# A reordered ScalarE queue in a fused attention and scan stage, with the first block's queries and keys loaded one stage earlier

## The chip, the cores and the metric

The kernel runs on one core of a Trainium2 chip. The metric is the device time of one execution in microseconds, the median of repeated runs. A profile of one execution gives the span from the first to the last instruction and what each engine did in it.

## The reference

One step of a hybrid diffusion backbone over 256 prompt tokens and 4096 grid tokens (64 rows of 64), width 1024. A normalised, modulated input goes through one input projection of 3616 columns. Four groups of 256 columns are then mixed: neighbourhood attention (A), a gated short convolution (B), a Fourier mix (C) and a gated linear attention in both directions (D). Each is gated, and one output projection adds them to the input. The attention, cut to what matters:

```python
# 4 heads of 64; every query sees 8 x 16 neighbours (with a bias table) and 512 context keys
s_lat = einsum('bhrqd,bhrikd->bhrqik', qg, kg) + bias      # -inf outside the 16 columns
s_ctx = einsum('bhrqd,bhcd->bhrqc', qg, ck)
p = softmax(concatenate([s_lat, s_ctx], -1))
o = p_lat @ vg + p_ctx @ cv
# beside it, group D: chunks of 64 tokens, forward and backward, with a running state
state = decay * state + k_end.T @ v ; o = (causal q_dec @ k_inv.T) @ v + q_dec @ state
```

## The kernel before

The kernel is a row of stages with a barrier of all engines between them: `modulation_stage`, `projection_stage` twice (pass 0 writes queries, keys, values and what the scan needs to HBM; pass 1 does the columns of the Fourier and convolution groups), `attention_scan_stage`, `fourier_stage`, `output_stage`. Every engine runs its own instruction list in order and waits on counting semaphores.

**The projection pass.** It goes over 34 tiles of 128 tokens, 32 of the grid and two of the prompt. SyncE's list holds the loads: in the turn of tile t it issues the rows of tile t+3 (`load_rows`, used by ScalarE's `square`) and the transposed rows of tile t+2 (`load_turned`, used by VectorE's `norm`), and then waits for the results of tile t and sends them. The first two tiles and the last are written out, the others are a loop. VectorE normalises tile t+1 while TensorE multiplies tile t, which it does in three groups of columns; the factor for the norm comes from a small product after the first group.

**The attention stage.** The grid is cut into 8 blocks of 8 rows (the last block goes first, then 0 to 6), each into 4 tiles of 8 x 16 = 128 queries, so 32 tiles, and two prompt tiles follow. A tile has four heads; tile i, head h is unit v = 4 i + h. `query_tiles` yields the tiles, the middle ones from a loop. Buffers alternate by the parity of the head (`s_sb`, `p_t`, `ps_w`, `ps_c`, `neg_m`, `r_total`), of the tile (`q_t`, `v_win`, `scan`, `kv`, `o_sb`) or of the block (`k_dup`, `k_low`, `q_blk`). For each unit u the work goes so:

- TensorE, `turn(u)`: four transposes of the window probabilities into `ps_t[0]`, four of the context probabilities into `ps_t[1]`; it needs `exp_done`, counted by the context exponential of u. Then `scores(u+2)`: window and context scores into `ps_w` and `ps_c`. Then `values(u)`: 32 small products of `p_t` with the values, into `ps_o`. It waits for both copies of `ps_t`, for `o_done` >= v+1, and in head 0 for the tile's loads and for `od_done`. Then in three of the four heads a piece of group D's scan (`scan_scores`, `scan_updates`, `scan_out`).
- VectorE: the row's sum and reciprocal, the copy of `ps_t[0]`, `maxima(u+2)` (maximum of the context scores, window scores plus bias with their maximum, the negative maximum, which counts `max_done`), and the scan's mask and updates.
- ScalarE, in turn u: the copy of `ps_t[1]` into `p_t`, in head 0 the scan's copy `copy_scan(i-1)` (counts `od_done`), `exps(u+2)` with a window exponential (L1176) and a context exponential (L1177), and `scale_out(u)` (L1187): the output times the reciprocal into `o_sb`, counting `o_done`. `o_done` starts at 1, so `o_done` >= v+1 means that the scalings of all units before v are done.

```python
            def values(tile, h):          # TensorE
                pe.wait_ge(t0_sb, v + 2)
                pe.wait_ge(o_done, v + 1)
```

SyncE's list in tile i: the values, scan and `kv` loads of tile i+1 once tile i-1's products are done; in column tile 0 the queries of the next block, in 1 and 2 its keys; in the first two blocks bias loads; then a wait for the fourth `scale_out` of tile i (`o_done` >= 4 i + 5), the store of `o_sb` to `ya`, the scan's output of tile i-1. At the stage's start it issues the first block's queries (6 loads) and keys (6), the bias, the values, `scan` and `kv`, the state and two more bias sets. ScalarE's own queue loads the context keys and values at the same time.

Of the kernel before, what the change touches and what calls it, by code (L numbers as in the profile page):

```python
# [18 lines left out]
F32 = mybir.dt.float32  # L19
# [258 lines left out]
def token_tiles(eng, first, apart):  # L278

    grid = N_GRID // P
    for t in range(first):
        yield t, t % 2, 0
    with eng.Fori(first // 2, (grid - apart) // 2) as n:
        for s in range(2):
            yield n * 2 + s, s, 0
    for t in range(grid - apart, LAST + 1):
        yield t, t % 2, kind(t)


def projection_stage(nc, io, keep, which):

# [9 lines left out]
    with stage(nc) as (ctx, new_sem):  # L305
# [57 lines left out]
        else:  # L363
# [10 lines left out]
            ps_g = ps("ps_g", [P, 2, 2, P])  # L374
            u_done, u_mm, u_sb, dft_mm, dft_sb, hg_done, rows_done, zero_out = (
                sem(n) for n in ("u_done", "u_mm", "u_sb", "dft_mm", "dft_sb", "hg_done", "rows_done", "zero_out"))
        block = ctx.enter_context(nc.Block())
        FIRST = 2
        SENDS = 9 * 16
# [10 lines left out]
        def _(sp):  # L390
# [19 lines left out]
            def send_gla(t):  # L410
# [5 lines left out]
                for d, apart, at in ((0, 512, 1024), (1, 520, 512)):  # L416
                    to = io["scan"][d, bass.ds(t, 1)].rearrange("a k n -> (a k) n")
                    for h in range(2):
# [4 lines left out]
                sp.dma_start(io["kv"][:, bass.ds(tok, P), 0:W_GRP].rearrange("d s c -> s d c"),  # L423
                             ke_rows.rearrange("s (d c) -> s d c", d=2)).then_inc(gla_sent, 16)

            for t, s, j in token_tiles(sp, FIRST, 4):
                tok = t * P
                if which == 0:
                    ahead(sp, (t - 1) * P * (2 * W_GRP * 4), (t - 1) * (HD * SCAN_W * 4), tok * (2 * W_GRP * 4))
# [31 lines left out]
            if which == 0:  # L461
                send_gla(LAST)
                sp.wait_ge(gla_sent, SENDS * (LAST + 1))
                for s in range(2):
                    sp.wait_ge(t_sent[s], 16 * (LAST + 2))
                    sp.wait_ge(rows_sent[s], 16 + 48 * (LAST // 2 + 1))
                sp.wait_ge(cache_out, 64)
            else:
                for s in range(2):
                    sp.wait_ge(t_sent[s], 16 * (LAST // 2 + 2))  # L470
                    sp.wait_ge(rows_sent[s], 16 + 32 * (LAST // 2 + 1))
                sp.wait_ge(zero_out, 48)

        @block.gpsimd
        def _(pool):
# [386 lines left out]
        yield 32 + c, 8, None, c, 0  # L862


def attention_scan_stage(nc, io, keep):

# [19 lines left out]
    with stage(nc) as (ctx, new_sem):  # L888
# [2 lines left out]
        two = lambda name, shape, dt=F32: [sb(f"{name}{s}", shape, dt) for s in range(2)]  # L891
        psum = lambda name: ctx.enter_context(nc.psum_tensor("a_" + name, [P, 512], F32))

        k_dup = two("k_dup", [P, NH, BK], F32R)
        k_low = two("k_low", [P, NH * BK], F32R)
        q_blk = two("q_blk", [P, NH, BQ], F32R)
        q_t = two("q_t", [P, NH, P], F32R)
        q_d = two("q_d", [P, NH, P], F32R)
        ck_f = sb("ck_f", [P, NH, PAST])
# [50 lines left out]
        def next_tile(i, jb, b, c, kb):  # L950
# [8 lines left out]
                return i + 1, jb + 1, None, 0, 1 - kb  # L959
            return i + 1, jb + 1, jb, 0, 1 - kb  # L960

        def units_ahead(tile, h):

            if h < 2:
                return tile, h + 2
            nxt = next_tile(*tile)
            return (nxt, h - 2) if nxt else (None, None)

        @block.sync
        def _(sp):  # L970
# [46 lines left out]
                    sp.dma_start(bias[q * QB_C:(q + 1) * QB_C, e, :, at:at + WIN_H * WIN_KC],  # L1017
                                 io["btab"][e, :, :, first - r + WIN_H - 1:first - r + 2 * WIN_H - 1, :].rearrange("h q r x -> q h (r x)")).then_inc(bias_in[e], 16)

            load_queries(0, BLOCKS - 1, 0)  # L1020
            load_keys(0, BLOCKS - 1, 0, range(2))
            sp.wait_ge(bias_clear, 1)
            load_bias(0, BLOCKS - 1)
            load_values(0, BLOCKS - 1, 0)
# [133 lines left out]
        def _(act):  # L1158
# [6 lines left out]
            act.wait_ge(ck_in, 32)  # L1165
            act.activation(ck_dup[:, :, :], ck_f[:, :, :], ACT.Copy).then_inc(ck_hi_done, 1)

            def exps(tile, h):
                i, jb, b, c, kb = tile
                p = h % 2  # L1170
                act.wait_ge(max_done, 4 * i + h + 1)
                if b is None:
                    act.activation(s_sb[p][:, 0:N_PROMPT], ps_c[p][:, 0:N_PROMPT], ACT.Exp, bias=neg_m[:, p:p + 1],
                                   accum_out=total[:, p:p + 1]).then_inc(exp_done, 1)
                else:
                    act.activation(s_sb[p][:, 0:N_WIN], s_sb[p][:, 0:N_WIN], ACT.Exp, bias=neg_m[:, p:p + 1], accum_out=sums[:, p, 0:1])  # L1176
                    act.activation(s_sb[p][:, WIN_P:], ps_c[p][:, :], ACT.Exp, bias=neg_m[:, p:p + 1],  # L1177
                                   accum_out=sums[:, p, 1:2]).then_inc(exp_done, 1)

# [14 lines left out]
                act.activation(od_sb[s][:, :, :].rearrange("t d n -> t (d n)"), ps_g[:, :], ACT.Copy).then_inc(od_done, 1)  # L1194

            first = (0, 0, BLOCKS - 1, 0, 0)
            exps(first, 0)
            exps(first, 1)
            for tile in query_tiles(act):
                i, jb, b, c, kb = tile  # L1200
                for h in range(NH):
                    v = 4 * i + h
                    if b is not None:
                        act.wait_ge(t_done, 2 * v + 2)
                        act.activation(p_t[h % 2][:, WIN_P:], ps_t[1][:, :], ACT.Copy).then_inc(t1_sb, 1)
                    if h == 0 and (not isinstance(i, int) or i):
                        copy_scan(i - 1, 1 - c % 2)
                    ahead_tile, ahead_h = units_ahead(tile, h)
                    if ahead_tile:
                        exps(ahead_tile, ahead_h)  # L1210
                    scale_out(tile, h)
            copy_scan(LAST_STEP, LAST_STEP % 2)

        @block.tensor
# [558 lines left out]
def build(nc, io):  # L1773

    with ExitStack() as ctx:
        sb = lambda name, shape: ctx.enter_context(nc.sbuf_tensor(name, shape, F32))
        keep = {"ident": sb("ident", [P, P]), "mod": sb("mod", [P, 2, K8, 2])}
        modulation_stage(nc, io, keep)
        projection_stage(nc, io, keep, 0)
        projection_stage(nc, io, keep, 1)  # L1780
        attention_scan_stage(nc, io, keep)
        fourier_stage(nc, io, keep)
        output_stage(nc, io, keep)

# [55 lines left out]
```

## Time and profile before

| | us |
|---|---|
| median of 3 runs (lowest, highest) | 2887.41 (2885.74, 2889.26) |
| the profiled execution's own time | 2884.65 |
| its span, first to last instruction | 2882.9 |
| attention stage, first instruction to the last values of the prompt tiles | 1630.8 to about 2300 |
| busy in the span: TensorE, VectorE, ScalarE, GpSimd | 2549.0, 1261.2, 971.1, 795.0 |

Times in the rows are microseconds from the span's start, and mean durations in the groups are nanoseconds. PE is TensorE's matrix work, ACT ScalarE, DVE VectorE, POOL GpSimd, SPq the list of transfers that SyncE issues (the time there is that of the issue, not of the transfer). L1267 is line 1267 of the kernel before.

### The profile page before, as it was taken

What the parts mean: (1) busy time and instruction counts of PE and PEld (TensorE: products, weight loads), DVE (VectorE), ACT (ScalarE), POOL (GpSimd) and SP (SyncE); (2) the same over time, 40 slices, a digit from 0 to 9 for tenths busy, and PEclk for the clock granted to TensorE, in tenths of its full rate; (3) what the DMA queues carried; (4) which work ended last, traced back from release to release, by engine and by line L of the source; (5) the groups of instructions that cost most, each with busy time, mean ns of one, the idle gap of its engine ahead of it and who ended that gap; (6) DMA issues with size and microseconds to landing.
All of it is one profiled execution on the core that took longest, in us unless ns stands there. A gap on an engine that the chain in (4) does not pass through costs nothing. (4 is left out here: it accounts for less than half of the span.)

```text
span 2882.9 us, 53072 instructions
## 1 busy us (share of the span) xinstructions
PE 2549.0 (88%) x18772; PEld 2050.2 (71%) x18772; DVE 1261.2 (44%) x2644; ACT 971.1 (34%) x1991; POOL 795.0 (28%) x1273
## 2 busy tenths in 40 slices
PE   3899999999999689999999577888888754899999
PEld 1688888888888578888888456666666622688887
DVE  2534434343443243333333145665666511666665
ACT  2444444444444332222222134544545411211110
POOL 2223333332333200000000134434444300444442
PEclk8999999999999889999999789999999978899999
DMA  7433333333333342222222488876777599666664
GB/s 286 139 108 113 116 121 102 117 120 106 115 115 104 112 168 100 95 95 95 95 95 88 108 175 182 180 163 157 167 164 167 122 282 245 219 205 206 206 205 143
DMA packets 286657, 425.19 MB, mean 147 GB/s; under 512 B 45045, under 2 KB 203029, under 8 KB 282795
## 3 DMA queue, kind: packets, MB, share of 16 engines
q1 hardware_dynamic: 273132, 389.25, 47.3%
q10 hardware_dynamic: 12831, 32.85, 3.3%
q8 instruction: 93, 1.52, 0.2%
q0 software_dynamic: 544, 1.09, 0.2%
q14 instruction: 57, 0.47, 0.1%
HBM read 288.74 MB, written 134.34 MB: 147 GB/s over the span
## 5 line engine op out<-in xcount | busy, mean ns | idle before, releaser
L258 PE MATMUL p_ps_m<-p_w_hi,p_h_hi 128*128 128x512 f32 x1904 | 771.1, 405 | 20.3 <-DVE p_h_lo L768 19.5
L259 PE MATMUL p_ps_m<-p_w_lo,p_h_hi 128*128 128x512 f32 x1904 | 750.7, 394 | 0.0
L260 PE MATMUL p_ps_m<-p_w_hi,p_h_lo 128*128 128x512 f32 x1904 | 749.1, 393 | 0.0
L258 PEld LDWEIGHTS p_ps_m<-p_w_hi,p_h_hi 128*128 128x128 f32 x1904 | 359.2, 189 | 99.5 <-issue 20.3
L260 PEld LDWEIGHTS p_ps_m<-p_w_hi,p_h_lo 128*128 128x128 f32 x1904 | 358.8, 188 | 80.5
L259 PEld LDWEIGHTS p_ps_m<-p_w_lo,p_h_hi 128*128 128x128 f32 x1904 | 359.5, 189 | 72.6
L258 PE MATMUL o_ps_y<-o_w_hi,o_y_hi 128*128 128x512 f32 x544 | 218.4, 401 | 9.7 <-DVE o_y_lo L1744 9.7
L259 PE MATMUL o_ps_y<-o_w_lo,o_y_hi 128*128 128x512 f32 x544 | 218.2, 401 | 0.0
L260 PE MATMUL o_ps_y<-o_w_hi,o_y_lo 128*128 128x512 f32 x544 | 214.5, 394 | 0.0
L1267 PE MATMUL a_ps_o<-a_v_win,a_p_t 128*64 128x64 f32 x2112 | 94.2, 230 | 100.8 <-DMA a_kv<-s_kv 39.8
L1267 PEld LDWEIGHTS a_ps_o<-a_v_win,a_p_t 128*64 128x64 f32 x2112 | 77.1, 140 | 138.6 <-issue 89.9
L501 POOL TENSOR_TENSOR p_ve<-p_ss,p_eps 128x1 f32<-128x1 f32 x68 | 12.8, 189 | 563.6 <-ACT p_xr L565 563.6
L759 DVE TENSOR_TENSOR p_xt<-p_xt,p_ps_r 128x1024 f32<-128x1024 f32 x68 | 82.7, 1216 | 193.3 <-PE p_ps_r L668 193.3
L1176 ACT ACTIVATE a_s_sb<-a_s_sb,a_neg_m 128x480 f32<-128x480 f32 x128 | 89.0, 696 | 227.2 <-DVE a_neg_m L1349 227.2
L541 POOL TENSOR_TENSOR p_la<-p_la,p_cum 128x512 f32<-128x512 f32 x34 | 43.8, 1287 | 426.8 <-ACT p_cum L578 426.8
L762 DVE TENSOR_SCALAR p_xt<-p_xt,mod 128x128 f32<-128x128 f32 x544 | 146.0, 344 | 2.5
L258 PEld LDWEIGHTS o_ps_y<-o_w_hi,o_y_hi 128*128 128x128 f32 x544 | 102.9, 189 | 35.2 <-issue 10.0
L768 DVE TENSOR_TENSOR p_h_lo<-p_xt,p_h_hi 128x1024 fp32r<-128x1024 f32 x68 | 83.3, 1226 | 98.7 <-ACT p_h_hi L570 98.7
L1670 ACT ACTIVATE o_y_hi<-o_ps_t 128x512 fp32r<-128x512 f32 x68 | 36.9, 594 | 258.9 <-PE o_ps_t L1699 258.9
L1132 POOL TENSOR_TENSOR a_kv<-a_s_at,a_ones 64x256 f32<-64x256 f32 x68 | 49.2, 724 | 258.4 <-DMA a_kv<-s_kv 129.5
L260 PEld LDWEIGHTS o_ps_y<-o_w_hi,o_y_lo 128*128 128x128 f32 x544 | 102.8, 189 | 24.5
L259 PEld LDWEIGHTS o_ps_y<-o_w_lo,o_y_hi 128*128 128x128 f32 x544 | 103.0, 189 | 22.3
(202 smaller groups left out, 4469.7 us busy)
## 6 DMA issues: line engine op xcount, KB each, us to landing
p_xr<-in_x_sample SPq DMA_DIRECT2D x64, 512.0 KB, 3.9
p_xt<-in_x_sample_t SPq DMA_DIRECT2D x64, 512.0 KB, 4.6
a_scan<-s_scan SPq DMA_DIRECT2D x68, 258.0 KB, 5.6
s_scan<-p_w_raw SPq DMA_DIRECT2D x136, 128.0 KB, 2.4
a_kv<-s_kv SPq DMA_DIRECT2D x68, 256.0 KB, 6.3
a_v_win<-s_p SPq DMA_DIRECT2D x132, 128.0 KB
o_x<-in_x_sample SPq DMA_DIRECT2D x32, 512.0 KB, 4.9
out_y_sample<-o_y ACTq DMA_DIRECT2D x32, 512.0 KB, 4.4
```

What stands on the lines that cost most here:

```text
L258: pe.matmul(out, left_hi(k), right_hi(k), start=(k == 0), stop=False)
L259: pe.matmul(out, left_hi(k), right_lo(k), start=False, stop=False)
L260: last = pe.matmul(out, left_lo(k), right_hi(k), start=False, stop=(k == K8 - 1))
L501: pool.tensor_tensor(ve[s][:, :], ss[s][:, :], eps[:, 0:1], ALU.add).then_inc(ve_done, 1)
L541: pool.tensor_tensor(la[:, :, :], la[:, :, :], cum[:, :, :], ALU.subtract).then_inc(la_done, 1)
L759: dve.tensor_tensor(xt[s][:, :, :], xt[s][:, :, :], ps_r[:, s, :].unsqueeze(1).broadcast_to([P, K8, P]), ALU.mult).then_inc(normed, 1)
L762: last = dve.tensor_scalar(xt[s][:, k, :], xt[s][:, k, :], keep["mod"][:, 1, k, j:j + 1], keep["mod"][:, 0, k, j:j + 1], ALU.mult, ALU.add)
L768: dve.tensor_tensor(h_lo[s][:, :, :], xt[s][:, :, :], h_hi[s][:, :, :], ALU.subtract).then_inc(lo_done, 1)
L1132: pool.tensor_tensor(kv[d][s][here(d), c, W_GRP:], state[here(d), :], ones[here(d), 0:2, :].rearrange("k a b -> k (a b)"), ALU.mult).then_ ...
L1176: act.activation(s_sb[p][:, 0:N_WIN], s_sb[p][:, 0:N_WIN], ACT.Exp, bias=neg_m[:, p:p + 1], accum_out=sums[:, p, 0:1])
L1267: last = pe.matmul(ps_o[z * HD:z * HD + HD, at:at + HD], p_t[p][:, m * P + z * HD:m * P + z * HD + HD], val, start=(n == 0), stop=(n == le ...
L1670: act.activation(y_hi[s][:, 4 * b:4 * b + 4, :], ps_t[b][:, :, :], ACT.Copy).then_inc(hi_done, 1)
```

## The change

In the attention stage ScalarE's turn u is put in another order. `exps` is split into `exp_window` (with the wait for `max_done`) and `exp_context` (which counts `exp_done`). The turn now is: the copy of `ps_t[1]` for u, the context exponential of u+1, `scale_out` of u-1, in head 0 `copy_scan`, the window exponential of u+2. The last `scale_out` stands behind the loop. The lists of the other engines and all their waits are as before.

The buffers number 0 of `k_dup`, `k_low` and `q_blk` are now allocated before the second projection pass and live on through the attention stage. SyncE issues the twelve loads of the first block's queries and keys in the second projection pass, at the top of its turn of tile 1; the attention stage only sets the two semaphores to what these loads would have counted.

```diff
@@ projection_stage, SyncE
+            def load_early():
+                b = ROWS // QB_R - 1
+                low_keys = early["k_low"][0:HD, :].rearrange("k (h t) -> k h t", h=NH)
+                low_q = early["k_low"][HD:P, 0:NH * QB_R * GRID_W].rearrange("k (h t) -> k h t", h=NH)
+                queries = slice(b * QB_R * GRID_W, (b + 1) * QB_R * GRID_W)
+                keys = slice(row_base(b) * GRID_W, (row_base(b) + WIN_KR) * GRID_W)
+                for h in range(2):
+                    half = slice(h * HD, h * HD + HD)
+                    for to, name, p, at in ((early["q_blk"][0:HD], "qk_hi", 0, queries), (low_q, "qk_hi", 0, queries), (early["q_blk"][HD:P], "qk_lo", 0, queries),
+                                            (early["k_dup"][0:HD], "qk_hi", 2, keys), (early["k_dup"][HD:P], "qk_hi", 2, keys), (low_keys, "qk_lo", 2, keys)):
+                        sp.dma_start(to[:, h::2, :].bitcast(F32), io[name][p:p + 2, half, at].rearrange("p k t -> k p t")).then_inc(early_in, 16)
+
             for t, s, j in token_tiles(sp, FIRST, 4):
+                if early and isinstance(t, int) and t == 1:
+                    load_early()
...
                 sp.wait_ge(zero_out, 48)
+                sp.wait_ge(early_in, 12 * 16)
@@ attention_scan_stage
-        k_dup = two("k_dup", [P, NH, BK], F32R)
-        k_low = two("k_low", [P, NH * BK], F32R)
-        q_blk = two("q_blk", [P, NH, BQ], F32R)
+        k_dup = [early["k_dup"], sb("k_dup1", [P, NH, BK], F32R)]
+        k_low = [early["k_low"], sb("k_low1", [P, NH * BK], F32R)]
+        q_blk = [early["q_blk"], sb("q_blk1", [P, NH, BQ], F32R)]
...
+        def unit_before(tile, h):
+            i, jb, b, c, kb = tile
+            return (tile, h - 1) if h else ((i - 1, jb, b, (c + 3) % 4, kb), NH - 1)
+
+        def unit_after(tile, h):
+            return (tile, h + 1) if h + 1 < NH else (next_tile(*tile), 0)
@@ SyncE
-            load_queries(0, BLOCKS - 1, 0)
-            load_keys(0, BLOCKS - 1, 0, range(2))
+            sp.sem_inc(q_in[0], 96)
+            sp.sem_inc(k_in[0], 96)
@@ ScalarE
             first = (0, 0, BLOCKS - 1, 0, 0)
-            exps(first, 0)
-            exps(first, 1)
+            exp_window(first, 0)
+            exp_context(first, 0)
+            exp_window(first, 1)
             for tile in query_tiles(act):
...
                         act.wait_ge(t_done, 2 * v + 2)
                         act.activation(p_t[h % 2][:, WIN_P:], ps_t[1][:, :], ACT.Copy).then_inc(t1_sb, 1)
+                    next_one, next_h = unit_after(tile, h)
+                    if next_one:
+                        exp_context(next_one, next_h)
+                    if not isinstance(i, int) or v:
+                        scale_out(*unit_before(tile, h))
                     if h == 0 and (not isinstance(i, int) or i):
                         copy_scan(i - 1, 1 - c % 2)
                     ahead_tile, ahead_h = units_ahead(tile, h)
                     if ahead_tile:
-                        exps(ahead_tile, ahead_h)
-                    scale_out(tile, h)
+                        exp_window(ahead_tile, ahead_h)
+            scale_out((LAST_STEP, BLOCKS, None, 1, 0), NH - 1)
             copy_scan(LAST_STEP, LAST_STEP % 2)
```

## Rows read from the trace of the kernel before

**Rows 1.** Stretches: length, busy time by engine, clock, DMA share, GB/s.

```profile
1630.00:1666.00 36.00, 3.73 (x8) 1.57 (x8) 5.40 (x10) 4.80 (x7) 9.50 (x17) 0.50 0.96 203
2000.00:2150.00 150.00, 125.50 (x2180) 101.47 (x2179) 93.43 (x258) 76.08 (x203) 59.96 (x112) 0.98 0.73 168
```

**Rows 2.** Groups by line, TensorE, 1694 to 2278: busy, mean, idle before, releasers.

```profile
L1267 PE MATMUL a_ps_o<-a_v_win,a_p_t 128*64 128x64 f32 x1984 | 87.4, 230 | 84.9 <-DMA a_kv<-s_kv 31.8 <-ACT a_p_t L1205 29.1 <-DVE a_p_t L1390 15.9
```

**Rows 3.** Timeline of one tile, TensorE: start, duration, engine, line; idle before.

```profile
2136.15 0.66 PE L1241 MATMUL a_ps_t<-ident,a_s_sb 128*128 128x128 f32 x4
...
2138.47 0.69 PE L1267 MATMUL a_ps_o<-a_v_win,a_p_t 128*64 128x64 f32 x16 [0.34 <-ACT a_od_sb L1194]
2140.63 0.66 PE L1241 MATMUL a_ps_t<-ident,a_s_sb 128*128 128x128 f32 x4
...
2143.11 0.69 PE L1267 MATMUL a_ps_o<-a_v_win,a_p_t 128*64 128x64 f32 x16 [0.50 <-DVE a_p_t L1390]
2145.27 0.65 PE L1241 MATMUL a_ps_t<-ident,a_s_sb 128*128 128x128 f32 x4
...
2147.18 0.69 PE L1267 MATMUL a_ps_o<-a_v_win,a_p_t 128*64 128x64 f32 x16
2148.26 0.66 PE L1241 MATMUL a_ps_t<-ident,a_s_sb 128*128 128x128 f32 x4
...
2151.20 0.69 PE L1267 MATMUL a_ps_o<-a_v_win,a_p_t 128*64 128x64 f32 x16 [0.96 <-ACT a_p_t L1205]
2153.21 0.65 PE L1241 MATMUL a_ps_t<-ident,a_s_sb 128*128 128x128 f32 x4
```

**Rows 4.** Timeline of the same tile, ScalarE.

```profile
2136.19 0.30 ACT L1187 ACTIVATE a_o_sb<-a_ps_o,a_r_total 128x64 f32<-128x64 f32 x1
2137.28 0.60 ACT L1205 ACTIVATE a_p_t<-a_ps_t 128x512 f32<-128x512 f32 x1 [0.79 <-PE a_ps_t L1246]
2137.77 0.59 ACT L1194 ACTIVATE a_od_sb<-a_ps_g 128x512 f32<-128x512 f32 x1
...
2149.60 0.67 ACT L1177 ACTIVATE a_s_sb<-a_ps_c,a_neg_m 128x512 f32<-128x512 f32 x1
...
2150.27 0.30 ACT L1187 ACTIVATE a_o_sb<-a_ps_o,a_r_total 128x64 f32<-128x64 f32 x1
2150.46 0.59 ACT L1205 ACTIVATE a_p_t<-a_ps_t 128x512 f32<-128x512 f32 x1
```

**Rows 5.** Timeline, TensorE: first transposes of tile 1 and of the first prompt tile.

```profile
1693.96 0.66 PE L1241 MATMUL a_ps_t<-ident,a_s_sb 128*128 128x128 f32 x4
...
2277.65 0.44 PE L1241 MATMUL a_ps_t<-ident,a_s_sb 128*128 128x128 f32 x2
```

**Rows 6.** Two lines' instructions: the `v_win` issues (ns), the `kv` loads' landing (us).

```profile
L1001 SPq DMA_DIRECT2D a_v_win<-s_p x128: 529/624/7320, 1645.7 to 2248.4; - x128
...
DMA to landing us min/median/max: 4.1/6.3/13.1
```

**Rows 7.** Timeline of the attention stage's start.

```profile
1630.81 0.70 SPq L985 DMA_DIRECT2D a_q_blk<-s_qk_hi  x1
...
1638.88 6.73 SPq L1017 DMA_DIRECT2D a_bias<-s_btab  x8
...
1641.71 2.29 DVE L1332 TENSOR_TENSOR a_ck_low<-a_ck_f,a_ck_dup 64x2048 fp32r<-64x2048 f32 x1 [15.30 <-ACT a_ck_dup L1166]
1645.65 15.16 SPq L1001 DMA_DIRECT2D a_v_win<-s_p  x4
...
1664.48 0.60 SPq L1009 DMA_DIRECT2D a_kv<-s_kv  x1
...
1677.53 1.12 PE L1267 MATMUL a_ps_o<-a_v_win,a_p_t 128*64 128x64 f32 x16 [7.98 <-DMA a_kv<-s_kv]
```

**Rows 8.** Timeline of the second projection pass: a load of SyncE, a norm of VectorE.

```profile
1042.08 0.33 SPq L392 DMA_DIRECT2D p_xr<-in_x_sample  x1
...
1063.17 1.22 DVE L759 TENSOR_TENSOR p_xt<-p_xt,p_ps_r 128x1024 f32<-128x1024 f32 x1 [5.05 <-PE p_ps_r L668]
```

More of the change, by code:

```diff
@@ L289, in token_tiles, with projection_stage @@
         yield t, t % 2, kind(t)
-def projection_stage(nc, io, keep, which):
+def projection_stage(nc, io, keep, which, early=None):
     blocks = [(QA, 1024), (AF, 2 * RANK), (QD, 1024)] if which == 0 else [(UC, 512), (BB, 1024)]
@@ L376, in projection_stage @@
                 sem(n) for n in ("u_done", "u_mm", "u_sb", "dft_mm", "dft_sb", "hg_done", "rows_done", "zero_out"))
+            early_in = sem("early_in")
         block = ctx.enter_context(nc.Block())
@@ L862, in query_tiles, with attention_scan_stage @@
         yield 32 + c, 8, None, c, 0
-def attention_scan_stage(nc, io, keep):
+def attention_scan_stage(nc, io, keep, early):
     PT = N_PROMPT // P
@@ L1166, in _, with exp_window @@
             act.activation(ck_dup[:, :, :], ck_f[:, :, :], ACT.Copy).then_inc(ck_hi_done, 1)
-            def exps(tile, h):
+            def exp_window(tile, h):
                 i, jb, b, c, kb = tile
@@ L1171, in exps, with exp_context @@
                 act.wait_ge(max_done, 4 * i + h + 1)
+                if b is not None:
+                    act.activation(s_sb[p][:, 0:N_WIN], s_sb[p][:, 0:N_WIN], ACT.Exp, bias=neg_m[:, p:p + 1], accum_out=sums[:, p, 0:1])
+            def exp_context(tile, h):
+                i, jb, b, c, kb = tile
+                p = h % 2
                 if b is None:
@@ L1175, in exps @@
                 else:
-                    act.activation(s_sb[p][:, 0:N_WIN], s_sb[p][:, 0:N_WIN], ACT.Exp, bias=neg_m[:, p:p + 1], accum_out=sums[:, p, 0:1])
                     act.activation(s_sb[p][:, WIN_P:], ps_c[p][:, :], ACT.Exp, bias=neg_m[:, p:p + 1],
@@ L1779, in build @@
         projection_stage(nc, io, keep, 0)
-        projection_stage(nc, io, keep, 1)
-        attention_scan_stage(nc, io, keep)
+        with ExitStack() as inner:
+            first = lambda name, cols: inner.enter_context(nc.sbuf_tensor(name, [P, NH, cols], F32R))
+            early = {"k_dup": first("k_dup0", WIN_KR * GRID_W), "q_blk": first("q_blk0", QB_R * GRID_W),
+                     "k_low": inner.enter_context(nc.sbuf_tensor("k_low0", [P, NH * WIN_KR * GRID_W], F32R))}
+            projection_stage(nc, io, keep, 1, early)
+            attention_scan_stage(nc, io, keep, early)
         fourier_stage(nc, io, keep)
```

## The prediction

> **What bounds the kernel now.** The change touches the attention stage and one transfer ahead of it, so I first read the stretches of the stage by engine and clock, then the group of matmuls that carries TensorE's idle time there, then one undisturbed tile instruction by instruction on TensorE and ScalarE, then the stage's first loads.
>
> The stretches show two regimes. While the stage starts, TensorE works 3.73 of 36 us and the DMA engines are busy at 0.96 of their time with 203 GB/s: the start is bound by transfers. In the middle TensorE is busy 125.5 of 150 us at a granted clock of 0.98 [rows 1]. There its idle time stands almost whole before one group, the first value products of a unit (a unit is one head of one tile): 84.9 us, ended by a late `kv` load (31.8 us), by ScalarE's copy of the transposed probabilities (29.1) or by VectorE's (15.9) [rows 2].
>
> One tile without a late load takes 2153.21 - 2136.15 = 17.06 us. From the first transpose of a unit to its first value product its four units take 2.32, 2.48, 1.91 and 2.94 us, 9.65 in all; the rest is TensorE's own work [rows 3]. Only the fourth waits for ScalarE's ordinary copy: its transposes start at 2148.26, the copy at 2150.46, because ScalarE was still in the two exponentials and the scaling queued ahead of it [rows 4]. The 31 tiles from 1693.96 to 2277.65 take 583.69 us [rows 5], 18.83 each, so 31 x (18.83 - 17.06) = 54.8 us lie above the undisturbed tile; late loads, and what follows them, are most of that.
>
> **Part one: the order on ScalarE.** Nothing is added; each unit u still has one copy, two exponentials and one scaling. Before, ScalarE's turn u ran copy(u), both exponentials of u+2, scaling(u). Now it runs copy(u), the context exponential of u+1, scaling(u-1), and at h=0 the scan's copy, then the window exponential of u+2. What goes is the fourth unit's late copy. What comes is a wait: TensorE starts `values(u)` only when `o_done` has counted scaling(u-1), and scaling(u-1) now stands behind copy(u) and an exponential. Behind the waiting `values` on TensorE are the scan's products and the next unit's transposes, so everything is later.
>
> The new distance from a unit's first transpose to its values, from rows: the copy starts 2137.28 - 2136.15 = 1.13 us after it, the next ScalarE instruction 0.49 later (2137.28 to 2137.77), the context exponential and its accumulator read hold ScalarE 0.67 (2149.60 to 2150.27), the scaling lasts 0.30, and some 0.11 passes until TensorE starts (copy's end 2138.36 to values 2138.47) [rows 3, 4]. That is 2.70 us. In unit 0 the scan's copy follows: 0.19 (2150.27 to 2150.46) after the scaling's start, 0.59 long, so 1.13 + 0.49 + 0.67 + 0.19 + 0.59 + 0.11 = 3.18, say 3.2. The four units now take 3.20 + 2.70 + 2.70 + 2.70 = 11.30 instead of 9.65: +1.65 us a tile, +51 us over 31 tiles. The units lose 0.88, 0.22 and 0.79 and the fourth gains 0.24.
>
> I cost three things at nothing. The window exponential still starts when VectorE's maximum is there: in the tile shown the context exponential of that pair started 4.3 us after unit 2's first transpose (2145.27 to 2149.60), the window one before it some 0.7 earlier, and ScalarE is free at 2.6, or 3.1 in unit 0. The context exponential of u+1 ends about 2.3 us after the first transpose of u, before TensorE needs it. The two prompt tiles have no copy.
>
> Some of the 51 us is given back by late loads: TensorE waits for them less when it comes later itself. But SyncE sends a tile's result when the fourth scaling is counted and only then issues the next loads. That scaling ended 0.34 us into the next tile (2136.19 + 0.30) [rows 4] and will end 2.6 in: issue is 2.26 us later, need is 1.65 + 0.88 = 2.53 later. So a late load gains only 0.27 us directly. It gains up to 1.65 more where the issue of the `v_win` loads was stalled by a full queue: four of them take 2.5 us by the median of 624 ns, one alone up to 7.32 [rows 6], and a longer tile gives the queue time to drain. For about 16 late tiles (the waits of [rows 2] at some 2 us each) that is 4 to 31 us; I take 1.0 us each, 16 us. Part one: +51 - 16 = **+35 us**, bounds +20 and +47.
>
> **Part two: queries and keys early.** Six loads of 64 x 2 x 512 and six of 64 x 2 x 960 four-byte words, 4.5 MB, leave the start of the attention stage. SyncE issued them from 1630.81 to 1638.88, 8.07 us, ahead of the bias, value and scan loads; then the four value loads took 15.16 us to issue (2.5 at the median), so SyncE's list runs 8.07 + 8 to 12.7 = 16 to 21 us earlier. The first `kv` landed 12.5 us after its issue (1665.08 to 1677.53) against a median of 6.3, worth up to 6 more. The other bound is the low part of the context keys, ready at 1641.71 + 2.29 = 1644.0, which allows 16 us at the first scores [rows 6, 7]. The later loads of the first tiles move with SyncE's list. The first values, which ended this start at 1677.53, come 16 to 27 us earlier; I take **-22**, what 4.5 MB cost at 203 GB/s.
> The Trainium skill (DMA: Bandwidth & Descriptors, Specifications) limits one core to about 358 GB/s from HBM. An estimate by that page is 12.6 us for these bytes, and the sum would then be +22 us in all. The trace held 203 GB/s with the engines 0.96 busy, and I go by the trace.
>
> The twelve issues now stand in the projection pass, ahead of SyncE's loads of its tiles 3 and 4. Those were issued from 1042.08 and the first is wanted by VectorE's normalisation at 1063.17 [rows 8]: 21.1 us. With 22.3 us of transfer ahead and 6.3 to land it comes at 1070.7, 7.5 us late for VectorE. I take 0, since VectorE prepares a tile ahead: TensorE still has two of three column groups of the tile in hand as cover. Without that cover it costs 7.5.
>
> **Sum.** +35 - 22 + 0 = +13 us. The profiled execution took 2884.65 us and would take 2897.7; the median of the runs shown is 2.8 above it, so I predict 2900 us.
>
> **Rivals.**
> *The late loads hide the longer units (faster).* If a tile is set by `kv` landing rather than by TensorE's chain, the 54.8 us above the undisturbed tile absorb the new wait. All absorbed, the stage takes 31 x 18.71 = 580 us against 583.7, and with -22 the time is 2887.4 - 26 = 2861. It decides from a give-back of 51 - 22 + 6 = 35 us, 2.2 per late tile. For it: 31.8 us of named waits. Against it: the loads are issued 2.26 later, which nearly cancels. Chance 0.19.
> *The start does not shrink.* If the bias, value and scan loads set the first values by themselves, only SyncE's 8 us go: 35 - 8 = +27, 2914. Against it: 12 of 15.16 us of stall and 0.96 busy engines. Chance 0.11.
> *The projection stalls.* The loads of tiles 3 and 4 wait out the early ones and TensorE waits: +7.5 more, 2907. Chance 0.05.
> The Trainium skill (DMA: Bandwidth & Descriptors, Queues, rings and completion order) says that an engine consumes one ring's descriptors in order, which is the order this rival needs; no row of the kernel before has these loads one behind the other.
> *The clock falls.* If the added 0.8 us gaps cost TensorE its full clock, each tile loses about as much as one after a long wait, some 1.5 us: 31 x 1.5 = +46, 2946. Against it: 0.98 granted over 150 us with waits of up to 1 us in every tile [rows 1, 3]. Chance 0.03.
>
> **Numbers.** The forecast has 0.62. Its own range is +20 - 27 = -7 to +47 - 16 + 7.5 = +38.5, so 2880 to 2926. Some 0.2% (5.8 us) is what a measurement of this kernel tells from no change. Of the 0.62 I put 0.46 above it, 0.15 inside it and 0.01 below. The first rival puts 0.16 below and 0.03 inside; the other three (0.19) are slower. So faster 0.17, same 0.18, slower 0.65. The 80% range goes from inside the first rival, 2876, to 2922.
>
> **What the next profile shows.** Right: value products wait for ScalarE's scaling into `o_sb`, not for its copy, in every unit; unit distances of 3.2, 2.7, 2.7, 2.7; a mean tile of (583.7 + 35) / 31 = 20.0 us; the first values some 22 us after the stage's start instead of 47; the projection's normalisation of tile 3 late, its TensorE not. Wrong: a mean tile under 19.3, which would mean that late loads gave back over 35 us; first values later than 35 us into the stage; a TensorE gap in the projection's fourth tile; a granted clock under 0.95 in the middle.

## The result and the profile after

The changed kernel takes 2902.44 us (median of 5 runs, 2896.79 to 2905.7), the kernel before beside it 2887.41 (5 runs, 2885.67 to 2889.35). The ratio is 1.0052, with a 95% interval of 1.0037 to 1.0066: slower by 15 us, against a forecast of 2900. One of the six executions of the kernel that has the early loads alone (see the experiments) took 9273.78 us at a granted clock of 0.45 and stands in no ratio. The profiled execution of the changed kernel took 2905.7 with a span of 2904.0, 21.1 more than the span of before. In the changed kernel L1277 and L1282 are the transposes, L1303 the value products, L1236 ScalarE's copy, L1198 and L1207 the window and context exponentials, L1217 the scaling, L1224 the scan's copy.

Two stretches of the changed kernel, the start of the attention stage and its middle, with the columns of [rows 1]:

```profile
1636.50:1672.50 36.00, 15.36 (x150) 11.16 (x152) 11.40 (x25) 9.75 (x19) 15.79 (x29) 0.55 0.88 167
2000.00:2150.00 150.00, 117.07 (x2027) 95.02 (x2029) 87.51 (x242) 71.82 (x189) 55.03 (x103) 0.98 0.71 161
```

In the first 36 us TensorE now works 15.4 us instead of 3.7. In the middle it works 117.1 of 150 instead of 125.5, at the same granted clock of 0.98: every engine does less per microsecond there, so the chain between them has become longer, or it waits more for loads. The group that carried the idle time before [rows 2] says which link, TensorE over the 31 tiles:

```profile
L1303 PE MATMUL a_ps_o<-a_v_win,a_p_t 128*64 128x64 f32 x1984 | 87.7, 230 | 125.1 <-ACT a_o_sb L1217 68.2 <-ACT a_od_sb L1224 28.6 <-DMA a_kv<-s_kv 25.9
```

It waits 125.1 us instead of 84.9, and the releasers are new: ScalarE's scaling (68.2) and the scan's copy that follows it in head 0 (28.6), where ScalarE's and VectorE's copies of the probabilities stood before. One undisturbed tile on TensorE, to set beside [rows 3]:

```profile
2146.72 0.66 PE L1277 MATMUL a_ps_t<-ident,a_s_sb 128*128 128x128 f32 x4
...
2149.91 0.69 PE L1303 MATMUL a_ps_o<-a_v_win,a_p_t 128*64 128x64 f32 x16 [1.21 <-ACT a_od_sb L1224]
...
2152.07 0.66 PE L1277 MATMUL a_ps_t<-ident,a_s_sb 128*128 128x128 f32 x4
...
2154.92 0.69 PE L1303 MATMUL a_ps_o<-a_v_win,a_p_t 128*64 128x64 f32 x16 [0.88 <-ACT a_o_sb L1217]
...
2157.08 0.66 PE L1277 MATMUL a_ps_t<-ident,a_s_sb 128*128 128x128 f32 x4
...
2159.78 0.69 PE L1303 MATMUL a_ps_o<-a_v_win,a_p_t 128*64 128x64 f32 x16 [0.72 <-ACT a_o_sb L1217]
...
2160.86 0.66 PE L1277 MATMUL a_ps_t<-ident,a_s_sb 128*128 128x128 f32 x4
...
2163.56 0.69 PE L1303 MATMUL a_ps_o<-a_v_win,a_p_t 128*64 128x64 f32 x16 [0.72 <-ACT a_o_sb L1217]
...
2165.58 0.66 PE L1277 MATMUL a_ps_t<-ident,a_s_sb 128*128 128x128 f32 x4
```

From the first transposes to the value products the four units take 3.19, 2.85, 2.70 and 2.70 us, and the tile 18.86 instead of 17.06. Before, TensorE waited in three of the four units, each time for another engine's late copy; now it waits in all four, and for ScalarE alone. ScalarE in the third unit of that tile, as [rows 4] for before:

```profile
2158.21 0.60 ACT L1236 ACTIVATE a_p_t<-a_ps_t 128x512 f32<-128x512 f32 x1 [1.46 <-PE a_ps_t L1282]
2158.71 0.68 ACT L1207 ACTIVATE a_s_sb<-a_ps_c,a_neg_m 128x512 f32<-128x512 f32 x1
2159.28 0.20 ACT L1207 ACTIVATION_READ_ACCUMULATOR a_s_sb<-a_ps_c,a_neg_m 128x1 f32 x1
2159.37 0.31 ACT L1217 ACTIVATE a_o_sb<-a_ps_o,a_r_total 128x64 f32<-128x64 f32 x1
```

ScalarE idles 1.46 us, takes the copy at 2158.21, then the exponential that nobody needs yet, and only then the scaling of the unit before, whose input had long been there. The values start 0.41 after the scaling's start, at 2159.78. In the idle 1.46 us the scaling would have had its place; what it costs there is tried below.

The start of the stage, as [rows 7]:

```profile
1636.53 1.70 POOL L1111 MEMSET a_bias<- 128x1920 f32 x1 [55.16 <-POOLq L81]
1638.26 3.69 SPq L1042 DMA_DIRECT2D a_bias<-s_btab  x8
1641.99 3.92 SPq L1026 DMA_DIRECT2D a_v_win<-s_p  x4
1646.23 2.29 DVE L1368 TENSOR_TENSOR a_ck_low<-a_ck_f,a_ck_dup 64x2048 fp32r<-64x2048 f32 x1 [14.16 <-ACT a_ck_dup L1191]
1648.62 0.74 PE L1266 MATMUL a_ps_w<-k_dup,a_q_t 128*128 128x480 f32 x1 [17.24 <-DVE a_ck_low L1368]
...
1650.08 0.60 SPq L1034 DMA_DIRECT2D a_kv<-s_kv  x1
...
1663.49 1.12 PE L1303 MATMUL a_ps_o<-a_v_win,a_p_t 128*64 128x64 f32 x16 [5.90 <-DMA a_kv<-s_kv]
```

The four value loads are issued in 3.92 us instead of 15.16, the last `kv` 13.55 us after the stage's first instruction instead of 33.67, and the first values come 26.96 after it instead of 46.72. The scores now wait for the low part of the context keys (L1368). Before, they waited for the queries' and keys' loads:

```profile
1660.32 0.74 PE L1230 MATMUL a_ps_w<-a_k_dup,a_q_t 128*128 128x480 f32 x1 [34.61 <-DMA a_k_low<-s_qk_lo]
```

The first values still wait for `kv`, as before.

First transposes of tile 1 and of the first prompt tile, as [rows 5]:

```profile
1681.42 0.66 PE L1277 MATMUL a_ps_t<-ident,a_s_sb 128*128 128x128 f32 x4
...
2299.55 0.44 PE L1277 MATMUL a_ps_t<-ident,a_s_sb 128*128 128x128 f32 x2
```

The 31 tiles take 618.13 us instead of 583.69, 19.94 each.

The second projection pass, where the twelve early issues stand, as [rows 8]:

```profile
1046.66 0.69 SPq L437 DMA_DIRECT2D q_blk<-s_qk_hi  x1
...
1055.32 0.59 SPq L393 DMA_DIRECT2D p_xr<-in_x_sample  x1
...
1072.30 1.06 ACT L581 ACTIVATE p_xr<-p_xr 128x1024 f32<-128x1024 f32 x1 [9.67 <-DMA p_xr<-in_x_sample]
1073.35 0.36 ACT L660 ACTIVATE p_u_tok<-p_ps_m 128x256 f32<-128x256 f32 x1
...
1073.54 1.22 DVE L775 TENSOR_TENSOR p_xt<-p_xt,p_ps_r 128x1024 f32<-128x1024 f32 x1 [10.86 <-DMA p_xt<-in_x_sample_t]
```

What needs the two loads behind the early ones starts 17 and 17.6 us after their issue. VectorE's norm waits 10.86 us for one of them, ScalarE's square (L581) 9.67 for the other, and with the square `u_tok` (L660) behind it. TensorE waits for `u_tok` twice in the pass, by the list of its waits (microseconds in all, times, the longest):

```profile
PE p_ps_u L748 <- ACT p_u_tok L660: 3.7, 2, 3.1
```

The longer of the two waits ends at 1035.85, ahead of the first early issue, so it is not theirs (before, there was one of 1.0 in the same place). Theirs is the other:

```profile
1073.77 0.44 PE L748 MATMUL p_ps_u<-ident,p_u_tok 128*128 128x128 f32 x2 [0.61 <-ACT p_u_tok L660]
```

From one issue of `s_g` to the next, the tile there takes 19.1 us (1062.65 to 1081.75), where the same tile took 17.98 before (1058.09 to 1076.07).

**Where the span's 21.1 us are.** The 31 tiles +34.4 (618.13 - 583.69); from the stage's first instruction to tile 1's transposes -18.3 (44.89 against 63.15); the projection from the early loads to the stage +1.1; the tail -0.8. The remaining +4.6 lie ahead of the early loads, in work that the change doesn't touch; 2.1 of it is the longer wait for `u_tok` at 1035.85, and why it is longer is open.

### The profile page after: what moved, and what is told of

Same layout as the page of the kernel before. It is cut to its first block and busy times, and to the rows that moved or that the text cites. A ratio compares the mean times of both kernels' runs of the same rounds, so it can differ in the third digit from the quotient of the medians.

```text
span 2904.0 us, 53072 instructions
## 1 busy us (share of the span) xinstructions
PE 2558.7 (88%) x18772; PEld 2058.2 (71%) x18772; DVE 1263.5 (44%) x2644; ACT 973.8 (34%) x1991; POOL 794.2 (27%) x1273
## 5 line engine op out<-in xcount | busy, mean ns | idle before, releaser
L258 PEld LDWEIGHTS p_ps_m<-p_w_hi,p_h_hi 128*128 128x128 f32 x1904 | 359.7, 189 | 100.1 <-issue 20.5
L1303 PE MATMUL a_ps_o<-a_v_win,a_p_t 128*64 128x64 f32 x2112 | 95.4, 232 | 138.8 <-ACT a_o_sb L1217 70.5
L1303 PEld LDWEIGHTS a_ps_o<-a_v_win,a_p_t 128*64 128x64 f32 x2112 | 79.7, 142 | 177.6 <-issue 130.9
L1236 ACT ACTIVATE a_p_t<-a_ps_t 128x512 f32<-128x512 f32 x128 | 76.4, 597 | 212.4 <-PE a_ps_t L1282 212.4
L1198 ACT ACTIVATE a_s_sb<-a_s_sb,a_neg_m 128x480 f32<-128x480 f32 x128 | 89.1, 696 | 133.1 <-DVE a_neg_m L1385 133.1
```

The lines of the kernel that those rows point to most:

```text
L258: pe.matmul(out, left_hi(k), right_hi(k), start=(k == 0), stop=False)
L1303: last = pe.matmul(ps_o[z * HD:z * HD + HD, at:at + HD], p_t[p][:, m * P + z * HD:m * P + z * HD + HD], val, start=(n == 0), stop=(n == le ...
```

## The experiments

Each kernel ran beside the kernel before on the same chip. The readings from their traces, with the two kernels of the case; "floor" is a tile in which no load is late, "mean" that of the 31 tiles, both from first transposes to first transposes. The ratio comes from the executions of both kernels on one chip, where the kernel before had medians of 2887.34 to 2888.32 us; it is not the quotient of two medians of the table. Floors and means are from one execution each:

| kernel | time, us | ratio to before (95%) | floor | mean | mean - floor |
|---|---|---|---|---|---|
| before | 2887.41 | 1 | 17.06 | 18.83 | 1.77 |
| changed | 2902.44 | 1.0052 (1.0037 to 1.0066) | 18.86 | 19.94 | 1.08 |
| order only | 2926.34 | 1.0133 (1.0112 to 1.0153) | 18.87 | 20.02 | 1.15 |
| early loads only | 2872.52 | 0.9935 (0.9916 to 0.9954) | 17.05 | 19.04 | 1.99 |
| scaling before the exponential | 2877.43 | 0.9955 (0.9937 to 0.9972) | 16.55 | 19.23 | 2.68 |
| scaling first | 2866.41 | 0.9918 (0.9902 to 0.9934) | 16.38 | 18.91 | 2.53 |
| changed, loads before the store | 2880.91 | 0.9971 (0.996 to 0.9981) | 18.85 | 19.23 | 0.38 |
| scaling first, loads before the store | 2840.77 | 0.9836 (0.9823 to 0.9849) | 16.38 | 18.02 | 1.64 |
| the same, scan's output a turn earlier | 2837.69 | 0.9823 (0.9799 to 0.9848) | 16.38 | 18.04 | 1.66 |

How far a mean can be trusted shows in two kernels with the same lists in this stage: the changed kernel's 31 tiles took 618.13 us and those of the last experiment, where only the place of the early loads differs, 622.79, so two executions can differ by 0.15 us a tile.

The theory: the order on ScalarE costs the time, because the wait for `o_done` ahead of the values counts a scaling that was put behind an exponential; the early loads give back part. The rivals: it isn't the order but the loads in their new place, or the deferral of the scaling by a unit as such.

### The two parts alone

The order only: the twelve loads go back to the stage's start.

```diff
-            sp.sem_inc(q_in[0], 96)
-            sp.sem_inc(k_in[0], 96)
+            load_queries(0, BLOCKS - 1, 0)
+            load_keys(0, BLOCKS - 1, 0, range(2))
```

> Only the new order on ScalarE; queries and keys are loaded where they were before. Theory (the scaling behind an exponential sets the value products): undisturbed tiles take 18.7 to 18.9 us as in the changed kernel, unit distances 3.2, 2.85, 2.7, 2.7, mean tile near 20.0, so about +35 us: 2918 to 2926 us. Rival (the order costs little, and the tiles of the changed kernel are long because the early start moved their loads): under 2895 us and a mean tile under 19.2.

The early loads only: ScalarE's turn is that of the kernel before.

```diff
-                    if next_one:
-                        exp_context(next_one, next_h)
-                    if not isinstance(i, int) or v:
-                        scale_out(*unit_before(tile, h))
...
-                        exp_window(ahead_tile, ahead_h)
-            scale_out((LAST_STEP, BLOCKS, None, 1, 0), NH - 1)
+                        exps(ahead_tile, ahead_h)
+                    scale_out(tile, h)
```

> Only the early loads of the first block's queries and keys; ScalarE in the order of before. Theory (the two parts add up): undisturbed tiles of 17.06 us, the first value products some 27 us after the stage's start instead of 47, about -18 us in all: 2866 to 2873 us. Rival (what the start saves is lost in the projection pass or in later waits for loads): 2880 us or more.

The first took 2926.34 us against 2888.32 beside it, +38.0, just above what was expected; the second 2872.52, -15.8, inside it. The value products of the first, over 1690 to 2290:

```profile
L1287 PE MATMUL a_ps_o<-a_v_win,a_p_t 128*64 128x64 f32 x1920 | 83.9, 229 | 119.8 <-ACT a_o_sb L1201 64.4 <-DMA a_kv<-s_kv 26.6 <-ACT a_od_sb L1208 26.2
```

and of the second:

```profile
L1283 PE MATMUL a_ps_o<-a_v_win,a_p_t 128*64 128x64 f32 x1992 | 90.1, 233 | 95.8 <-DMA a_kv<-s_kv 39.7 <-ACT a_p_t L1221 28.7 <-DVE a_p_t L1406 16.7
```

The waits for the scaling (`o_sb`) and for the scan's copy behind it (`od_sb`) come with the order, and in the same amounts as in the changed kernel; without it the releasers are those of [rows 2]. The parts add: 38.0 - 15.8 = +22, and by the bounds of the two intervals +8 to +31, which holds the measured +15. The order is the loss, the early loads are the gain, and the loads are not what slows the tiles. In the second's trace the start saves 20.5 us up to tile 1's transposes (42.68 against 63.15), and the 31 tiles take 590.09 us, 6.4 more than before: with the old order too some of the start's gain is lost to later loads, though two executions of the same lists can differ by 4.7 (618.13 and 622.79).

### Deferring the scaling, or queueing it behind the exponential

The rival that remains: that the scaling comes a unit later at all. Two kernels keep it deferred, and the split exponentials and the early loads too, and change only where it stands in the turn. In the first, scaling and scan's copy come ahead of the context exponential:

```diff
-                    next_one, next_h = unit_after(tile, h)
-                    if next_one:
-                        exp_context(next_one, next_h)
                     if not isinstance(i, int) or v:
                         scale_out(*unit_before(tile, h))
                     if h == 0 and (not isinstance(i, int) or i):
                         copy_scan(i - 1, 1 - c % 2)
+                    next_one, next_h = unit_after(tile, h)
+                    if next_one:
+                        exp_context(next_one, next_h)
```

> The changed kernel with one thing moved: the scaling of u-1 and the scan's copy stand before the context exponential of u+1 instead of behind it. Theory (the exponential ahead of the scaling is the added wait): unit distances near 2.5, 2.5, 2.0, 2.0, undisturbed tile near 16.6 us, and with late loads coming back a mean tile of 18.6 to 19.3: 2865 to 2885 us. Rival (TensorE waits for something else, such as VectorE's copy or the loads): distances stay near 2.7 and the time within 10 us of the changed kernel's 2902.

In the second the scaling is the turn's first instruction, ahead of the copy:

```diff
+                    if not isinstance(i, int) or v:
+                        scale_out(*unit_before(tile, h))
                     if b is not None:
                         act.wait_ge(t_done, 2 * v + 2)
                         act.activation(p_t[h % 2][:, WIN_P:], ps_t[1][:, :], ACT.Copy).then_inc(t1_sb, 1)
```

> The changed kernel with the scaling of u-1 at the head of turn u, then the copy, the scan's copy, the context exponential, the window exponential. Theory (value products wait for whatever stands ahead of the last of copy and scaling): distances near 2.3, 2.5, 1.9 and 1.9 to 2.3, undisturbed tile 16.0 to 16.5 us, the next tile's loads issued about 0.8 us into the tile, mean tile 18.2 to 18.9: 2850 to 2872 us. Rival (the loads set the tiles once TensorE's chain is short): undisturbed tiles get shorter but the mean tile stays at 18.8 or above, 2868 us or more, no better than the early loads alone.

Measured: 2877.43 and 2866.41. The floor falls to 16.55 (units of 2.52, 2.48, 2.03 and 2.10) and to 16.38 (2.32, 2.48, 1.91 and 2.27), below the 17.06 of before. The value products of the second, over the same stretch:

```profile
L1303 PE MATMUL a_ps_o<-a_v_win,a_p_t 128*64 128x64 f32 x2016 | 91.5, 233 | 85.0 <-DMA a_kv<-s_kv 50.9 <-DVE a_p_t L1426 17.2 <-ACT a_p_t L1238 9.1
```

No wait for `o_sb` is left among the first. So the deferral itself is harmless: the floor is below that of the early loads alone, and the time is 6.1 us below theirs, with intervals that overlap. What costs 36 us (2902.44 - 2866.41) is the place of the scaling, and in head 0 of the scan's copy, behind the copy and the exponential; 25 of them are the exponential's (2902.44 - 2877.43). But the mean tile is 18.91, just above what I had expected and where the rival had put it, because what the floor gave, the late `kv` took: 50.9 us, twice the 25.9 of the changed kernel. A floor 0.67 shorter than with the old order and early loads (17.05) brought only 0.13 a tile (19.04 to 18.91), 0.2 by the times. Here the first rival of the prediction, loads that hide what the chain does, is seen at work, in the other direction.

### The late loads

A late load costs more than its wait. In the changed kernel, a tile without one and the tile with the longest wait, with the columns of [rows 1], and the value products that end this wait:

```profile
1762.72:1781.57 18.85, 15.32 (x275) 12.37 (x272) 11.42 (x32) 9.51 (x25) 6.21 (x13) 1.00 0.79 169
2025.31:2049.55 24.24, 17.88 (x276) 14.85 (x273) 11.62 (x32) 9.52 (x25) 7.52 (x15) 0.86 0.83 186
```

```profile
2031.51 1.12 PE L1303 MATMUL a_ps_o<-a_v_win,a_p_t 128*64 128x64 f32 x16 [4.22 <-DMA a_kv<-s_kv]
```

The wait is 3.01 us longer than the 1.21 of the undisturbed tile, and the tile 5.39: behind the wait the granted clock has fallen, and the sixteen products take 1.12 us instead of 0.69.

SyncE's turn of tile i waits for tile i's fourth scaling and stores its result, and only then comes to the loads of tile i+2 at the top of the next turn. If that wait makes the `kv` late, the loads should go ahead of it. Both kernels below move the store of tile i-1 into turn i, behind the loads of tile i+1: `store_before` waits for `o_done` >= 4 i + 1, sends the result of tile i-1 and the scan's output of tile i-2.

```diff
                     load_values(nxt[0], nxt[2], nxt[3])
                     load_scan(nxt[0], nxt[3] % 2)
+                store_before(i, jb, b, c)
...
-                sp.wait_ge(o_done, 4 * i + 5)
-                if b is None:
-                    sp.dma_start(io["ya"][i * P:(i + 1) * P, :], o_sb[c % 2][:, :]).then_inc(o_sent[c % 2], 16)
...
+            store_before(STEPS, BLOCKS, None, 2)
```

One with the scaling first:

> The kernel with the scaling first, and on SyncE the next tile's value, scan and kv loads are issued before the stores of the tile just finished, so they no longer stand behind the wait for its last scaling. Theory (what is left above the undisturbed tile is loads issued late): the undisturbed tile stays at 16.4 us, the mean tile falls from 18.9 to 17.2 to 18.0: 2815 to 2845 us. Rival (the transfers themselves are at their rate, issue time is not the limit): mean tile above 18.5, 2855 us or more.

One with the changed kernel's order on ScalarE:

> The changed kernel with only that move on SyncE (loads of the next tile before the stores). Theory (the new order lengthens every tile by TensorE's wait for the scaling, and late loads add the rest): undisturbed tiles stay at 18.85 us and the mean falls from 19.9 to 19.0 to 19.3, 2872 to 2885 us, so near the kernel before although no load is late. Rival (the changed order costs time through the later issue of loads): tiles fall towards 17.5 us and the time below 2860.

Measured: 2840.77 and 2880.91. Value products, 1690 to 2240, of the first and of the second:

```profile
L1316 PE MATMUL a_ps_o<-a_v_win,a_p_t 128*64 128x64 f32 x1960 | 86.4, 231 | 62.8 <-ACT a_od_sb L1237 37.1 <-DVE a_p_t L1439 13.2 <-ACT a_p_t L1251 8.9
```

```profile
L1316 PE MATMUL a_ps_o<-a_v_win,a_p_t 128*64 128x64 f32 x1824 | 78.5, 226 | 104.9 <-ACT a_o_sb L1230 63.2 <-ACT a_od_sb L1237 40.8 <-DVE a_p_t L1439 0.9
```

`kv` is no longer among the three that either list names. In the second, ScalarE's queue is nearly all that is left: the mean tile is 19.23, 0.38 above its floor. So the changed kernel's tile is 18.86 of chain, 0.7 of late loads (19.94 - 19.23, 22 us over the 31 tiles; the time falls by 21.5) and 0.4 of the rest. Of the rest's 12 us 3.5 are one gap: between tiles 15 and 16, where the loop that yields tiles 8 to 23 begins its second turn, TensorE stands idle for 3.3 to 3.6 us in every kernel of the table, and the profile names no releaser. With the loads out of the way the order is worth 2880.91 - 2840.77 = 40 us. The first kernel's mean tile of 18.02 is just above what I had expected, and its largest wait is a new one, which the next kernel looks at.

In the first kernel the scan's copy was late in some tiles because its buffer came free late: ScalarE's waits there, in the same stretch, show the store of the scan's output, which I had moved back by a turn:

```profile
ACT a_od_sb L1237 <- DMA s_od<-a_od_sb: 20.9, 12, 4.9
```

The last kernel sends it a turn earlier again:

```diff
-                if not isinstance(i, int) or i > 1:
-                    sp.wait_ge(od_done, i - 1)
-                    for d in DIRS:
-                        sp.dma_start(io["od"][d, bass.ds(tile_of(d, i - 2) * P, P), :], od_sb[c % 2][:, d, :]).then_inc(od_sent[c % 2], 16)
+                sp.wait_ge(od_done, i)
+                for d in DIRS:
+                    sp.dma_start(io["od"][d, bass.ds(tile_of(d, i - 1) * P, P), :], od_sb[1 - c % 2][:, d, :]).then_inc(od_sent[1 - c % 2], 16)
```

> As the kernel with the scaling first and the next tile's loads ahead of the store, but the scan's output of tile i-1 is sent in SyncE's turn of tile i, as in the changed kernel, not one turn later. In the kernel without this edit ScalarE's scan copy waited 20.9 us in 12 instances for an earlier store of the scan's output, and TensorE's first value products waited 37.1 us for that copy. Theory: those 37.1 us hold a floor of about 0.35 to 0.7 us in 28 tiles (10 to 20 us), and the rest, some 15 to 21 us, is the late store; with the store a turn earlier ScalarE's wait for it falls under 8 us, the mean tile from 18.02 to 17.4 to 17.7, and the time from 2841 to 2820 to 2833. Rival: the store is late because the DMA engines are full, not because it is issued late; then the wait moves to the kv loads, the mean tile stays at 17.9 or more and the time within 5 us of 2841.

The theory fell. ScalarE's wait for that store is gone, but the time is 2837.69 us, 3.1 below and with an interval that covers the other, and the mean tile 18.04. The same group in this kernel:

```profile
L1312 PE MATMUL a_ps_o<-a_v_win,a_p_t 128*64 128x64 f32 x1960 | 86.0, 229 | 58.3 <-DMA a_kv<-s_kv 21.3 <-DVE a_p_t L1435 14.3 <-ACT a_od_sb L1233 10.6
```

What left `od_sb` came back at `kv`, as the rival said. Some 1.65 us a tile above the floor are left in both. That the transfers' total sets them is one reading; no kernel with fewer bytes was run, so it is not shown. It isn't all of it: in the longest tile of the first of the two kernels the DMA engines are busy 0.57 of the time, against 0.74 over its 31 tiles, and 3.27 of the tile's 25.15 us are the gap of the loop.

```profile
1934.69:1959.84 25.15, 17.84 (x276) 14.84 (x273) 11.67 (x32) 9.96 (x28) 11.42 (x22) 0.86 0.57 136
```

### The early loads' place in the projection

The early loads go behind the turn's own two loads instead of ahead of them.

```diff
             for t, s, j in token_tiles(sp, FIRST, 4):
-                if early and isinstance(t, int) and t == 1:
-                    load_early()
...
                     load_turned(t + 2, s, kind(t + 2))
+                if early and isinstance(t, int) and t == 1:
+                    load_early()
```

> The changed kernel with the twelve early loads issued behind the projection's own loads of that turn instead of ahead of them. Theory (the early loads hold up the rows and transposed rows of tiles 4 and 3): ScalarE's square of tile 4 and VectorE's normalisation of tile 3 wait for no load, TensorE's tile there takes 17.7 instead of 19.1 us, about -1 us; the attention stage is as in the changed kernel. Rival (the 1 us is not theirs): the tile stays at 19 us.

One execution, 2904.51 us, cannot tell a microsecond from none, so the reading is that of its trace. The square and the norm, ScalarE and VectorE:

```profile
1059.79 1.05 ACT L581 ACTIVATE p_xr<-p_xr 128x1024 f32<-128x1024 f32 x1
...
1065.00 1.22 DVE L775 TENSOR_TENSOR p_xt<-p_xt,p_ps_r 128x1024 f32<-128x1024 f32 x1 [5.05 <-PE p_ps_r L684]
```

The square waits for nothing, the norm for the product that it always waits for, with the 5.05 us of [rows 8]. TensorE takes `u_tok` in that tile without a wait:

```profile
1070.27 0.38 PE L748 MATMUL p_ps_u<-ident,p_u_tok 128*128 128x128 f32 x2
```

The tile, from send to send, takes 17.98 us as before (1059.92 to 1077.90), where the stalled one of the changed kernel took 19.1: 1.1 us, the price of the place.

## Why the prediction held, step by step

**The wait on the scaling.** The step that decided was right in kind, place and size: values wait for `o_sb` in every unit, and distances of 3.20, 2.70, 2.70 and 2.70 were forecast and 3.19, 2.85, 2.70 and 2.70 measured. The second unit is 0.15 longer; there the values start 0.57 after the scaling (2154.35 to 2154.92) instead of 0.41, and why is open. The floor rose by 1.80 a tile, 56 us over 31, where the sum had 51; the four distances add to 1.79 of it.

**What late loads give back.** It was put at 16 us, bounds 4 to 31, and was 21: the part above the floor fell from 54.8 us to 618.13 - 31 x 18.86 = 33.5. The longest issue of the `v_win` loads fell from the 7.32 us of [rows 6] to 3.26, as supposed. Both misses are about 5 us and cancel in this execution: part one is +34.4 against +35. The second of them is no firm miss: in the last experiment's execution, with the same lists in this stage, 622.79 - 31 x 18.86 = 38.1 are left above the floor, so late loads gave back 17 there and part one is +39.1. That the forecast's +35 was met so closely is luck; that it lies between 34 and 39 is not.

**The start.** The gain was put at 22 us, 16 to 27. SyncE's list runs 20.1 us earlier (33.67 - 13.55), inside the 16 to 21 worked out from the issues. The "up to 6 more" from a faster landing of `kv` didn't come: from the last `kv` issue to the first values it is 13.4 us now and was 13.05. So the first values gained 19.8, and tile 0, whose units are now longer too, took 1.5 of it back: 18.3 at tile 1. This term was mis-sized by 4 us, because I took the bytes at the stage's rate where the issue list set the gain. The list of what the profile would show has a slip besides: first values 22 us after the stage's start don't follow from a gain of 22, which gives 25; 27 were measured.
The estimate by the 358 GB/s of the Trainium skill (DMA: Bandwidth & Descriptors, Specifications) was 12.6; the start still moves 167 GB/s at a DMA share of 0.88, and the gain lies nearer the trace's rate.

**The projection.** Costed at nothing, and 1.1 us by the trace. The norm was late as forecast (5.8 us after its due time of 1067.8, if the pass is shifted by the 4.6 us that it started late; 7.5 was forecast). The step that I left out is the other load. The prediction has VectorE's norm at 1063.17 as the first to want one of the two; in the trace of before ScalarE's square wants the rows 5.2 us earlier:

```profile
1057.96 1.05 ACT L565 ACTIVATE p_xr<-p_xr 128x1024 f32<-128x1024 f32 x1
```

Behind the square in ScalarE's in-order queue is `u_tok`, which was 5.8 us late too. TensorE had 5.1 us in hand (before, `u_tok` was done at 1063.34 and its product started at 1068.44), so 0.61 us of waiting was left. The cover that the prediction counted on was there, and a little too short. The norm's delay may have a part in the rest: VectorE's copy behind it (L851) ends at 1079.69, TensorE's next product with that copy (L754) starts at 1079.74, 0.24 us later behind the `u_tok` product than before (5.97 and 5.73); the profile names no releaser there. The question that the prediction asks of each added wait, what is queued behind it, was asked for VectorE alone.
The Trainium skill (DMA: Bandwidth & Descriptors, Queues, rings and completion order) says that an engine consumes one ring's descriptors in order; the 9.67 and 10.86 us of wait for the two loads behind the early ones agree with it, and so does the lack of both waits when they go first.

**The rivals.** Late loads hiding the longer units: they hid 21 us of 56, short of the 35 from which the case turns. The start that doesn't shrink: it shrank by 18. The projection's stall: 1.1 of 7.5. The clock: 0.98 in the middle and 0.97 over the 31 tiles, both as before, and 1.00 in a tile with waits of 0.7 to 1.2 us in every unit.

**The sum.** The forecast had +13, the medians differ by +15.0 (+11 to +19 by the interval); the profiled execution's +21.1 holds 4.6 from ahead of the change, and is the slowest of its five. The mechanism of both parts is as forecast. That the time came within 2.4 us of 2900 is closer than the terms were known: the start's 4 us and the 5 us in which two executions of the same tiles differ are each larger.

## What to carry to other kernels

When an instruction is moved within an in-order queue, ask first which wait counts it, and what now stands ahead of it there: here a 0.31 us scaling was put behind a 0.68 us exponential, and with the same deferral and the same early loads another order of the same instructions turns a loss of 15 us into a gain of 22. In a queue that issues transfers, put the next loads ahead of a store that waits for late results; that was worth 21.5 and 25.6 us here and left the lists of the computing engines as they were. And when a chain is shortened, look at once at what waits next: of 0.67 us taken from the floor some 0.13 to 0.2 arrived, until the loads were moved too.

## What the runs showed of the hardware

- With 4.5 MB of transfers taken out of the stage's start, the first `kv` still came 13.4 us after the last `kv` issue (13.05 before), while the four value loads issued in 3.92 us instead of 15.16: the relief went into the issuing queue, not into the landing.
- The granted clock was 1.00 in a tile with a wait of 0.7 to 1.2 us ahead of the value products of every unit, and 0.86 in a tile in which TensorE waited 4.22 us for `kv`; that tile grew by 5.39 us where the wait was 3.01 longer.
- The DMA engines' busy share doesn't tell the rate: while the early loads went through the projection pass the profile has them busy for 1.01 of the time (its share can come out a little above 1) at 250 GB/s, and in the attention stage's start before for 1.00 at 209 GB/s. First the changed kernel, then the kernel before:

```profile
1046.70:1073.50 26.80, 26.46 (x120) 21.58 (x118) 5.68 (x13) 4.18 (x9) 0.52 (x2) 1.00 1.01 250
1645.00:1665.00 20.00, 3.73 (x8) 1.57 (x8) 2.25 (x6) 0.65 (x2) 3.37 (x8) 0.50 1.00 209
```

- At the border of the two turns of the loop over tiles TensorE stood idle for 3.3 to 3.6 us in every kernel, 3.41 before, with no releaser in the profile.
